# Norm factor of the attention heads by logarithm, exponential and one Newton step

**Profiler page.** The page is one execution under the profiler, slowest core; times in us unless marked ns, Lnnn a source line. Parts: engine busy times, 40 slices in busy tenths (PEclk is TensorE's granted clock), DMA queues, the critical chain, the costliest instruction groups (busy, mean ns, idle before and its releaser), DMA issues.

```text
span 3205.5 us, 54439 instructions
## 1 busy us (share of the span) xinstructions
PE 3165.0 (99%) x19372; PEld 2712.5 (85%) x19372; DVE 2318.7 (72%) x3385; ACT 1459.8 (46%) x2250; POOL 717.4 (22%) x629
## 2 busy tenths in 40 slices
PE   8999999999999999999999999999999999999999
PEld 8988988888998888889888788778878888888878
DVE  7888877667887767767776676567568776876765
ACT  5444446554544444444542433532552363543463
POOL 5999940111350000000300012001101100210200
PEclk9999999999999999999999999999999999999999
DMA  6555555565577767676643332124325543323435
GB/s 227 182 189 181 187 185 190 190 211 184 189 249 257 256 241 273 247 266 224 223 158 112 110 121 99 55 104 151 117 98 211 197 167 120 131 97 138 164 110 173
DMA packets 159866, 559.61 MB, mean 175 GB/s; under 512 B 17552, under 2 KB 23840, under 8 KB 159264
## 3 DMA queue, kind: packets, MB, share of 16 engines
q1 hardware_dynamic: 154144, 534.60, 47.6%
q0 software_dynamic: 5504, 22.04, 2.1%
HBM read 550.26 MB, written 6.31 MB: 174 GB/s over the span
## 4 chain that ended last, share of the span: by engine, by line
PE 65%; issue 20%; DVE 7%; DVEq 3%; ACT 2%; POOL 1%; POOLq 1%; DMA 1%; ACTq 0%; SPq 0%
PE psum L2307 12%; PE psum L2311 12%; PE psum L2308 12%; PE psum L2334 10%; PE psum L2335 5%; PE psum L2715 3%; DVE wlo L1445 2%; PE psum L2741 2%; PE psum L2725 2%; DVEq L1431 1%; POOL thirdcat L2905 1%; PE psum L2490 1%; PE psum L2643 1%; PE psum L2644 1%; PE psum L2647 1%
## 5 line engine op out<-in xcount | busy, mean ns | idle before, releaser
L1445 DVE TENSOR_TENSOR wlo<-raw,whi 128x1024 fp32r<-128x1024 f32 (+3 forms) x844 | 1045.6, 1248 | 343.3 <-ACT whi L909 314.7
L909 ACT ACTIVATE whi<-raw 128x1024 fp32r<-128x1024 f32 (+3 forms) x844 | 862.5, 1029 | 869.8 <-DMA raw<-in_stream 379.8
L2307 PE MATMUL psum<-hcat,whi 128*128 128x256 f32 (+1 forms) x2796 | 925.3, 331 | 3.7 <-DVE wlo L1445 2.8
L2311 PE MATMUL psum<-hcat,wlo 128*128 128x256 f32 (+1 forms) x2796 | 915.5, 327 | 4.0 <-DVE ada_t L1988 2.0
L2308 PE MATMUL psum<-hcat,whi 128*128 128x256 f32 (+1 forms) x2796 | 915.3, 327 | 0.0
L2334 PE MATMUL psum<-hcat,whi 128*128 128x512 f32 x2560 | 901.4, 396 | 1.7 <-POOL hcat L2905 0.9
L2335 PE MATMUL psum<-hcat,wlo 128*128 128x256 f32 x2560 | 717.1, 280 | 0.0
L2334 PEld LDWEIGHTS psum<-hcat,whi 128*128 128x128 f32 x2560 | 480.1, 188 | 122.6 <-issue 9.3
L2307 PEld LDWEIGHTS psum<-hcat,whi 128*128 128x128 f32 x2796 | 531.8, 190 | 59.8 <-issue 11.0
L2311 PEld LDWEIGHTS psum<-hcat,wlo 128*128 128x128 f32 x2796 | 531.7, 190 | 51.3 <-issue 4.9
L2308 PEld LDWEIGHTS psum<-hcat,whi 128*128 128x128 f32 x2796 | 532.1, 190 | 44.4 <-issue 0.5
(11 more groups left out here) (331 smaller groups left out, 3657.6 us busy)
## 6 DMA issues: line engine op xcount, KB each, us to landing
raw<-in_stream SPq DMA_DIRECT2D x978, 512.0 KB, 3.3
raw<-in_stream SPq DMA_DIRECT2D x18, 384.0 KB, 2.9
raw<-in_stream SPq DMA_DIRECT2D x24, 256.0 KB, 2.6
resid_dram<-X POOLq DMA_DIRECT2D x2, 2048.0 KB, 9.6
crow<-c_dram POOLq DMA_DIRECT2D x4, 1024.0 KB, 9.6
bias<-in_natten POOLq DMA_DIRECT2D x16, 256.0 KB, 2.9
X<-resid_dram POOLq DMA_DIRECT2D x4, 1024.0 KB, 6.7
raw<-in_stream SPq DMA_DIRECT2D x16, 192.0 KB, 2.4
```

What stands on the lines that cost most here:

```text
L909: act.activation(whi[:, c % HI_SLOTS, 0:n], raw[:, slot, 0:n], ACT.Copy).then_inc(hi_ready, 1)
L1445: vec.tensor_tensor(wlo[:, slot, 0:n], raw[:, slot, 0:n], whi[:, c % HI_SLOTS, 0:n].bitcast(F32), ALU.subtract).then_inc(lo_ready, 1)
L2307: pe.matmul(dst, h, cat[:, kk, c0:c0 + width], start=(q == 0 and k == 0), stop=False)
L2311: last = pe.matmul(dst, l_, cat[:, kk, c0:c0 + width], start=False, stop=(q == nq - 1 and k == nch - 1))
```

**Starting point.**

- median of 3 runs: 3205.99 us (3204.55 to 3209.45)
- profiled execution, own time: 3207.26 us
- its span: 3205.5 us
- TensorE busy: 3165.0 us, 99%
- VectorE busy: 2318.7 us, 72%
- ScalarE busy: 1459.8 us, 46%
- GpSimd busy: 717.4 us, 22%
- table load before a root, on ScalarE: 12 in all, 1.28 us each
- the job of rows 2 below: ScalarE's copy of the next job's squares: starts 2782.56 us, takes 0.42 us
- VectorE's remainder of the same squares: starts 2783.65 us, takes 0.62 us
- reciprocals of all norm factors, 256 and 512 wide: 39, together 106.7 us of VectorE

**Reference program.**

```python
EPS = 1e-6; HD = 64; H_A = 8; H_B = 12; HKV_B = 4      # 256 latent and 256 context tokens
def rms(x, w):
    y = x * lax.rsqrt(jnp.mean(x * x, axis=-1, keepdims=True) + EPS)
    return y * w
u = h @ w_in                                            # float32, 2048 channels in
qa, ka = rms(heads(qa, H_A), qn_a), rms(heads(ka, H_A), kn_a)
qb, kb = rms(heads(qb, H_B), qn_b), rms(heads(kb, HKV_B), kn_b)
qb, kb = apply_rope2d(qb, cos, sin), apply_rope2d(kb, cos, sin)
```

**Patch.** For heads a of layer 0 and heads b of both layers (24 jobs, eight per group), the variance and its square root and reciprocal are replaced: ScalarE takes the logarithm of the mean square plus epsilon, the exponential of minus half of it, and its square scaled by 1/128; VectorE takes one Newton step in two operations. The other jobs keep root and reciprocal.

```diff
+        def by_exponent(j):
+            return any(j in JOBS_OF[name] for name in ("a0", "b0", "b1"))
...
             def squares(j, a, b):
                 J = jobs[j]
                 if J["name"] in SPLIT:
                     n, i = J["src0"], 2 * (split_no(j) % 2)
                     act.wait_ge(sq_used, n - (j > 0 and jobs[j - 1]["name"] in SPLIT))
+                    if by_exponent(j - 2):
+                        act.wait_ge(stat_ready, j - 1)
                     act.activation(sq[:, i, 0:J["width"]], J["srcs"][0][0], ACT.Square)
...
+            def first_guess(j):
+                J = jobs[j]
+                r, half_square = rst_of(j), sq[:, 2 * (split_no(j) % 2), 0:J["width"]]
+                act.wait_ge(stat_ready, j)
+                act.wait_ge(sq_used, J["src0"] + 1)
+                act.activation(r, sum_of(j), ACT.Ln, bias=eps_col, scale=1.0 / HD)
+                act.drain()
+                act.activation(r, r, ACT.Exp, scale=-0.5)
+                act.drain()
+                act.activation(half_square, r, ACT.Square, scale=(2 * HD) ** -0.5).then_inc(sqrt_ready, 1)
+
             def root(j):
+                if by_exponent(j):
+                    return first_guess(j)
                 act.wait_ge(stat_ready, j + 1)
                 r = hx1_factor if by_token(j) else rst_of(j)
                 act.activation(r, r, ACT.Sqrt).then_inc(sqrt_ready, 1)
...
+            def refined(j, between):
+                J = jobs[j]
+                r, half_square = rst_of(j), sq[:, 2 * (split_no(j) % 2), 0:J["width"]]
+                if between:
+                    between()
+                vec.wait_ge(sqrt_ready, j + 1)
+                vec.scalar_tensor_tensor(half_square, sum_of(j), HD * EPS, half_square, ALU.add, ALU.mult).then_inc(stat_ready, 1)
+                fence()
+                vec.scalar_tensor_tensor(r, half_square, 1.5, r, ALU.subtract, ALU.mult)
+                fence()
+                ap, weight = J["scale"][0][0:2]
+                vec.scalar_tensor_tensor(ap, ap, weight, r, ALU.mult, ALU.mult)
+
             def deviation(j, between=None):
                 J = jobs[j]
+                if by_exponent(j):
+                    return refined(j, between)
...
+            vec.memset(eps_col, EPS)
```

More of the change, by code:

```diff
@@ L295, in build @@
     region("consts", CO["invcount"] * 4)
-    region("small", (96 * 2 + KD * 3 + 24 + LAYERS * H_B + S + 144) * 4)
+    region("small", (96 * 2 + KD * 3 + 24 + LAYERS * H_B + S + 152) * 4)
     region("work", 16 * KIB)
@@ L335, in build @@
     qk_weight = sb("qk_weight", [8], F32, "small", o)[:, 0:1]; o += 8 * 4
+    eps_col = sb("eps_col", [8], F32, "small", o)[:, 0:1]; o += 8 * 4
     q_factor = sb("q_factor", [H_C, 4], F32, "small", o); o += 24 * 4
```

**Outcome.** The edit hardly moved the run time (+0.27%).

The changed kernel took 3214.54 us (median of 9 runs, 3213.35 to 3219.11), the kernel before 3206.81 us (9 runs, 3204.55 to 3209.45). The ratio is 1.0027, with a 95% interval of 1.0018 to 1.0035: about 7.7 us more.

What follows compares the result with a forecast made beforehand. The prediction took TensorE to bound the kernel, with gain possible only in heads b of layer 1: about 0.4 us per tile over four or five tiles, 1.6 to 2 us. Sum: 3206.0 - 1.5 = 3204.5 us, range 3199.5 to 3209.5.

Steps and rivals of the forecast that it cites:

- Layer 0 never waits for VectorE, so it gains nothing, and ScalarE has room.: Heads a of layer 0: TensorE never stands still, VectorE does 28 of 40 us, ScalarE 13; freed VectorE time buys nothing.
- Only heads b of layer 1 can pay, some 1.7 us, the time that TensorE stands still there.: Layer 1's 256-wide tiles: VectorE works without pause, TensorE misses 0.22, 0.41 and 1.07 us in three windows, 1.7 in all.
- The factor is ready about 0.4 us earlier per job.: Heads b of layer 1: weighted product starts near 2785.6 instead of 2786.03, about 0.4 us per tile, 1.6 to 2 in all.
- No load is added, since logarithm and exponential share a table.: ScalarE in the changed jobs: the skill lists one set with both functions, so no load is added; no trace showed it.
- If no table is shared, about 2.1 us net per tile in six tiles, 3218 us, given a chance below one in ten.: Two 1.28 us loads per job's chain; VectorE loses about 2.1 us per tile, kernel about 3218 us; chance of slower 0.09.

**Why the prediction was wrong.**

The forecast was 3204.5 us, between 3199.5 and 3209.5; the kernel took 3214.54 us, 7.7 us more than before.

**The main cause is that logarithm and exponential did not share an activation table: every changed job loads two tables of 1.28 us in the chain from the sums to the factor.** In heads b of layer 1, where VectorE already set the pace, ScalarE took 4.5 us from the next job's squares to the end of the first guess (1.75 us with one table), VectorE stood 2.8 us per job, and its period went from 7.3 to 9.3 us. Loading once, ahead of each group, the table that has both functions, and changing nothing else, brought the whole change from +7.7 us to -0.8 us. With the change in layer 1 alone the same edit brought +3.2 to -3.2 us. Two loads per job put into the kernel before, with its root and reciprocal, gave the same period of 9.33 us and +2.8 us.

Point by point:

- *Layer 0 never waits for VectorE, so it gains nothing, and ScalarE has room.* Right for the stage itself: TensorE is 40 of 40 us busy there in both profiles, though ScalarE went from 13.4 to 28.5 us of the 40. Wrong as the end of the matter. The change makes VectorE's instruction stream 16 instructions longer, and a stall about 2.5 us longer appears 400 us later, at the first tile of the output projection. Sixteen idle drains on VectorE in the kernel before, and nothing else, brought most of that stall (2.9 us against 1.1; with the change 3.6 to 3.9) and +3.7 us (1.0 to 6.7) by the medians. The profile with the drains shows only some 1.7 us of that at the stall, so the longer stream as a cause is shown, its price is not settled, and the rest of the stall is open.
- *Only heads b of layer 1 can pay, some 1.7 us, the time that TensorE stands still there.* Right as a bound for that stretch: without the extra loads it became 1.4 and 1.6 us shorter.
- *The factor is ready about 0.4 us earlier per job.* Right with one table: the period fell by 0.3 us, from 7.29 to 6.99. The three activations took 1.4 us, as estimated.
- *No load is added, since logarithm and exponential share a table.* This is the step that failed: the sum put the loads at nothing, and the trace has 48 of them, 1.28 us each. The reason given was a page: the Trainium skill ("ScalarE: Activation LUTs", the section on table sets) lists one set with both functions. That such a set exists was confirmed: one explicit load served all eight jobs of a group. That it would be chosen no row showed, and here it was not. The same page of the Trainium skill prices a switch at about 2.7 us, a load of about 1.28 us and a drain. The traces agree on the load and show no time for a drain: ScalarE stood idle on average 0.02 us ahead of the first load of a job and 0.05 us ahead of the second, and without its two loads the chain was 2.7 us shorter, 1.4 us for each.
- *If no table is shared, about 2.1 us net per tile in six tiles, 3218 us, given a chance below one in ten.* The mechanism was the right one and its size per job good: 2.0 us. In total it was too dear: VectorE was 9.8 us behind the kernel before at the end of the 256-wide tiles, but 140 us later only 6.7 us of that were left, and 4.8 us with layer 1 changed alone. What absorbed the rest was not tested. It should have carried a far larger chance.

What the two parts add up to: +3.2 us for layer 1 and between +0.6 and +3.7 us for layer 0, measured three ways (the change there alone +0.6; the 16 drains +3.7; the whole change less layer 1 alone, both with one table, -0.8 against -3.2, so +2.4). The whole cost 7.7 and 8.0 us, so 1 to 4 us are not accounted for by the parts; the intervals of the single comparisons, about 3 us to either side, are wide enough to cover that. The profiles place more of it: in the 170 us around layer 0's output projection the four profiles of kernels with the change in layer 0 lost 3.8 to 5.0 us, of which 2.5 to 2.8 came with the stall itself and most of the rest right behind it, where TensorE's granted clock was 1.2 GHz for 3.4 or 6.8 us. In the 183 us with heads b of layer 1 the changed kernel's two profiles lost 6.7 and 7.9 us. The same stretches differ by 1 to 2 us between profiles of like kernels, depending on where the clock fell, so they do not settle the sum either.

The Trainium skill's page "ScalarE activation tables: per-element evaluation and per-set limits" (the section on table sets in the compiler and the runtime) says that the compiler back end places the loads by the greedy longest run. By that the logarithm and the exponential behind it would have had one set. The 48 loads here were not placed so; whether that back end placed them no run here shows.

**What to carry to other kernels.**

Count the table loads of the built kernel before trusting a pair of activation functions: what matters is the set that each function is given, not whether a common set exists, and one explicit load ahead of a group can put it right. Price a chain of dependent operations in the stage where its consumer sets the pace; 2.6 us of loads per job cost TensorE nothing in layer 0's 512-wide tiles of 11.4 us (the 671 us that hold them took no longer than in the kernel before; at the later output projection the changed kernels with the loads lost 3.8, 4.1 and 5.0 us and the one without them 3.9) and made most of the loss in 256-wide tiles. And a part that looks free may still move something else: compare all TensorE waits of both profiles, not only those near the change.

**What the runs showed of the hardware.**

Sixteen drains on an engine with slack made the kernel 3.7 us slower (1.0 to 6.7) by the medians, of which the profile shows less than 2. They moved a 16 KB instruction fetch by 1.3 us, to 2.7 us after the first reload's issue, and the reload of the context landed after 11.9 instead of 10.2 us. In the records of the profiles with the late fetch the last 4 KB packets of the reload come singly, one every 0.17 to 0.35 us over 2 us or more, as if one of the 16 DMA engines had fallen behind the others; that it is the engine which carried the fetch is argued, not shown.

The granted clock fell from 2.4 to 1.2 GHz for 3.4 us, twice in layer 1 of the changed kernel, right after TensorE had missed 3.04 and 1.97 us of a window of 5 us, and once near 2401 us behind the stall before the output projection. In the repeat of the changed kernel it fell once in each of the two places, for 6.8 us each time. With one table there was no fall in layer 1. At the output projection the fall is no sign of the change alone: with the two table loads per job in the kernel before it came too, behind a largest step of 1.89 us. Nor does it follow every such stall: with the sixteen drains TensorE's largest step was 3.26 us, and the clock stayed at 2.4 GHz. By the remainders' starts, 3.4 us at the lower clock cost 1.0 to 1.5 us near the output projection, 6.8 us cost 2.3.
